# An attention key tile between the value and the query tiles, and a later request for 40 of the triangular systems, in a fused encoder block on eight cores

## The chip, the cores and the metric

The kernel runs as one program on all 8 cores (two dies of four) of one Trainium2 chip. The metric is the device time, in microseconds, from the start of an execution to the end of its slowest core. Times of engines come from one profiled execution and are those of its slowest core, core 2, counted from that core's first instruction.

## The reference

One encoder layer over two groups of tokens (1024 and 256), width 1024. The normalised input is multiplied by one wide matrix; from the product come two branches, whose gated sum goes through an output matrix, an MLP and a last gated addition.

```python
u = rms_norm(h, norm_mix)
proj = u @ w_in
dn_qkv, dn_z, dn_b, dn_a, at_q, at_k, at_v, gate_dn, gate_at = split_cols(proj, IN_SPLITS)
qkv = jax.nn.silu(centred_depthwise_conv(dn_qkv, dn_conv_w))       # five taps along the tokens
dq, dk_, dv_ = split_cols(qkv, ...)                                # 4 + 4 + 8 heads of 128
dq, dk_ = repeat(l2_norm(dq)), repeat(l2_norm(dk_))
o_fwd = gated_delta_chunked(dq, dk_, dv_, g[:, :, 0], beta[:, :, 0])   # per chunk of 64 tokens a
o_bwd = flip(gated_delta_chunked(flip(dq), ...))                       # unit lower triangular solve
y_dn = (rms_norm(o_fwd + o_bwd, dn_out_norm) * silu(dn_z)) @ w_dn_branch
aq, ak = rope(rms_norm(at_q, q_norm)), rope(rms_norm(at_k, k_norm))
y_at = block_attention(aq, ak, at_v) @ w_attn_branch
merged = sigmoid(gate_dn) * y_dn + sigmoid(gate_at) * y_at
h = h + merged @ w_o            # then the MLP and the gated per-layer embedding
```

## The kernel before

Each core works through five phases, each closed by a barrier of its engines: a wide phase (0 to 344.2 us on core 2), an own phase (to 406.3), attention (to about 539), the delta rule (to about 654) and a tail.

**The wide phase** (`phase_wide`, line 387) computes the column tiles of `w_in` that are needed for all tokens, 128 columns at a time; `TILES_A` (line 81) is their order: one tile for beta and decay (ab), four key tiles (k), eight value tiles (v), four query tiles (q), two attention key tiles (ak) and two attention value tiles (av). `Q_AT`, 17, is the number of the first attention key tile. TensorE multiplies each tile but those of the queries in three passes of split numbers (`ring.high` and `ring.low`, lines 256 and 261, make the high and low parts on ScalarE and VectorE); a query tile is one pass, only over the core's own tokens (line 629). After its product a convolved tile goes through ScalarE's copy (line 694), VectorE's taps (line 891: 24 instructions for a value or key tile, 4 for a query), and ScalarE's Silu (lines 771, 772, and 754 for a query). Then come transposes on TensorE ("turn", line 586) and ScalarE's copy of them (line 720).

The small TensorE work is laid between the matmuls by hand: `wide_pieces` (line 325) gives every piece a step, eight steps (`KT`) to a tile. "decay", "rows" and "scores" are the work on one chunk of 64 tokens; `chunk_slot` (line 317) says in which tile each of the 21 chunks lies, and VectorE's scores (line 963) and GpSimd's masking follow it. "qones" are the sums of the queries' squares, which `root_queries` on ScalarE and `scale_queries` on VectorE turn into the queries' scale. A value tile's transposes lie two tiles behind it, those of the last two in the second query tile and in the first attention key tile.

Weights for the split tiles go through two stage buffers, the next request being made when a split is done; `load_query` and `query_place` bring the query weights to two stage buffers and two free work tiles (ScalarE's queue, line 460ff). `load_early` and `EARLY_AT` request the first seven tiles of the own phase from ScalarE, in tiles 17 to 20, as buffers come free.

**The own phase** (`phase_own`, line 1133) computes the 16 tiles that are needed for the core's own tokens alone: eight attention query tiles and eight of the gate z, one pass each (line 1174). Its other work is the normalising and rotating of the attention keys and queries (lines 1181 to 1249; a rotation needs the halves swapped, which four DMAs for each of four parts do, line 1199, issued from ScalarE's queue) and VectorE's elimination in the 128 systems that fill its partitions (lines 1088, 1091, 1126). The 40 other systems are read to 120 partitions for GpSimd's elimination in the attention phase; the wait for them is at that elimination's start. SyncE issues the loads in program order: the attention mask's row to 65 partitions, the 128 systems, tables, weights of tiles 7 on, with the 40 other systems ahead of tile 9's:

```python
for J in range(len(stream.early), N_OWN + stream.slots):
    if J == 9:
        solver.load_rest(e, d_n, io["c_unit"])
        stored.own_chunks(e)
    if J == 14:
        e.dma_start(p_in[:, :, :], io["p"].rearrange("k p t -> p k t")).then_inc(stream.p_landed, 16)
    stream.load(e, J)
```

`load_rest` (line 1117) issues three DMAs of the same 40 systems (line 1119) and one of a unit matrix. The attention phase lets TensorE add the mask as a product of 65 rows and stores the inverses from SyncE (line 1329).

## Time and profile before

| | us |
|---|---|
| median of 3 runs | 892.31 (892.16 to 895.39) |
| the profiled execution | 891.28 |
| its slowest core's span (core 2) | 889.5 |
| spans of the eight cores | 876.8 to 889.5 |
| TensorE busy on core 2 | 809.6 (91%) |
| VectorE busy | 456.5 (51%) |
| ScalarE busy | 313.9 (35%) |
| GpSimd busy | 266.5 (30%) |

A row of a timeline gives the start, the length, the engine, the line, the operation, the tiles it writes and reads, and how many like instructions it sums. The square bracket is the idle time of the engine ahead of it and the engine, tile and line that ended it. PE is TensorE, DVE is VectorE, ACT is ScalarE, POOL is GpSimd, SP is SyncE; SPq and ACTq are the requests of DMAs by these engines. L12 is line 12.

### The profile page before, as it was taken

The numbers are of one execution on the slowest core, as the hardware profiler recorded it, in microseconds if no ns is written. First come the engines' busy times: TensorE is split into PE (matmuls) and PEld (weight loads), VectorE is DVE, ScalarE is ACT, GpSimd is POOL, SyncE is SP. The second block draws the span as 40 slices with busy tenths as digits, with TensorE's granted clock in tenths as the row PEclk, the third lists the DMA queues.
The fourth block names the chain that finished last, engine by engine and source line by source line (L and its number), as shares of the span: only waits on it lengthen the run. The fifth ranks groups of instructions, "written<-read, shape, count | busy, mean of one in ns | idle before, by whom it ended". The sixth has DMA issues, their size and how long they took to land. (4 is left out here: it accounts for less than half of the span.)

```text
span 889.5 us, 13936 instructions; the slowest of 8 cores (876.8 to 889.5 us)
## 1 busy us (share of the span) xinstructions
PE 809.6 (91%) x5493; PEld 728.5 (82%) x5493; DVE 456.5 (51%) x824; ACT 313.9 (35%) x493; POOL 266.5 (30%) x249
## 2 busy tenths in 40 slices
PE   4989999999959998858999987999999999999998
PEld 3878888788848776756777776778989999999998
DVE  6589985787762332764999914555442111110003
ACT  7548764443334212824445432312030221110012
POOL 5320121323412532006999804778400000000000
PEclk9999988888869998979999999999999999999999
DMA  8312332343334237988221273875127777777771
GB/s 239 82 48 56 92 87 65 74 77 90 89 89 132 79 87 183 267 263 223 87 87 64 74 181 89 214 175 135 43 69 218 228 198 229 221 230 224 228 219 51
DMA packets 81811, 124.31 MB, mean 140 GB/s; under 512 B 34198, under 2 KB 54633, under 8 KB 81371
## 3 DMA queue, kind: packets, MB, share of 16 engines
q1 hardware_dynamic: 72211, 95.19, 39.8%
q10 hardware_dynamic: 9536, 28.23, 10.9%
q8 instruction: 44, 0.72, 0.4%
q14 instruction: 20, 0.16, 0.1%
HBM read 105.68 MB, written 15.97 MB: 137 GB/s over the span
## 5 line engine op out<-in xcount | busy, mean ns | idle before, releaser
L891 DVE SCALAR_TENSOR_TENSOR w_shared<-wd_acc,ct_taps,w_shared 128x171 f32<-128x171 f32 x288 | 118.3, 479 | 5.0 <-ACT w_shared L694 4.0
L637 PE MATMUL psum<-u_hi,wa_hi 128*128 128x352 f32 (+1 forms) x408 | 103.7, 365 | 11.3 <-DVE wa_lo L261 11.3
L637 PEld LDWEIGHTS psum<-u_hi,wa_hi 128*128 128x128 f32 (+1 forms) x408 | 69.0, 197 | 34.8 <-issue 28.5
L637 PE MATMUL psum<-u_lo,wa_hi 128*128 128x352 f32 (+1 forms) x408 | 91.9, 336 | 0.0
L637 PE MATMUL psum<-u_hi,wa_lo 128*128 128x352 f32 (+1 forms) x408 | 91.8, 335 | 0.0
L637 PEld LDWEIGHTS psum<-u_lo,wa_hi 128*128 128x128 f32 (+1 forms) x408 | 71.9, 196 | 1.6
L637 PEld LDWEIGHTS psum<-u_hi,wa_lo 128*128 128x128 f32 (+1 forms) x408 | 72.0, 196 | 1.5
L1052 POOL TENSOR_TENSOR wd_system<-wd_decay,ct_strict 57x456 f32<-57x456 f32 x21 | 25.1, 1195 | 154.6 <-ACT wd_decay L734 80.9
L1091 POOL TENSOR_TENSOR sv_rest<-sv_rest,sv_work 120x210 f32<-120x210 f32 (+43 forms) x56 | 48.8, 872 | 4.4
L1091 DVE TENSOR_TENSOR sv_mats<-sv_mats,sv_work 128x55 f32<-128x55 f32 (+27 forms) x55 | 48.7, 885 | 1.9
L1088 DVE TENSOR_TENSOR sv_work<-sv_mats 128x55 f32<-128x55 f32 (+27 forms) x55 | 48.3, 879 | 1.4
L1900 PE MATMUL psum<-tl_mlp_in,w_shared 128*128 128x172 f32 x320 | 47.6, 309 | 0.0
L1088 POOL TENSOR_TENSOR sv_work<-sv_rest,sv_mats 120x210 f32<-120x210 f32 (+43 forms) x56 | 46.3, 826 | 4.3
L1900 PE MATMUL psum<-tl_mid,w_shared 128*128 128x172 f32 x320 | 47.5, 309 | 0.0
L1900 PEld LDWEIGHTS psum<-tl_mlp_in,w_shared 128*128 128x128 f32 x320 | 46.9, 190 | 0.0
L1900 PEld LDWEIGHTS psum<-tl_mid,w_shared 128*128 128x128 f32 x320 | 46.9, 190 | 0.0
L1987 DVE TENSOR_TENSOR tl_mid<-psum,tl_positive 128x172 f32<-128x172 f32 x32 | 10.8, 337 | 66.6 <-ACT tl_positive L1942 66.6
L963 DVE TENSOR_TENSOR wd_score<-psum,dn_neg_beta 57x456 f32<-57x456 f32 x21 | 13.1, 625 | 60.2 <-PE psum L609 33.3
L1174 PE MATMUL psum<-u_own,w_shared 128*128 128x172 f32 x160 | 28.2, 341 | 14.1 <-DMA w_shared<-in_weights 9.9
L1656 POOL TENSOR_TENSOR dl_decayed_state<-dl_state,dn_whole 128x1024 f32<-128x1024 f32 x18 | 34.1, 1896 | 19.6 <-DVE dl_state L1777 19.6
L1174 PEld LDWEIGHTS psum<-u_own,w_shared 128*128 128x128 f32 x160 | 27.5, 215 | 15.2 <-DMA w_shared<-in_weights 10.5
L1777 DVE TENSOR_TENSOR dl_state<-dl_decayed_state,psum 128x512 f32<-128x512 f32 x36 | 23.6, 685 | 30.0 <-PE psum L1725 30.0
(283 smaller groups left out, 1566.7 us busy)
## 6 DMA issues: line engine op xcount, KB each, us to landing
w_shared<-in_weights SPq DMA_DIRECT2D x65, 512.0 KB, 4.6
w_stage<-in_weights SPq DMA_DIRECT2D x30, 512.0 KB, 4.7
w_stage<-in_weights ACTq DMA_DIRECT2D x21, 512.0 KB, 3.9
w_shared<-in_weights ACTq DMA_DIRECT2D x19, 512.0 KB, 4.3
wb_tiles<-in_weights SPq DMA_DIRECT2D x14, 512.0 KB, 4.5
dl_v<-dn_v SPq DMA_DIRECT2D x21, 256.0 KB, 4.5
dl_k<-dn_k ACTq DMA_DIRECT2D x34, 128.0 KB, 3.2
wd_kT<-in_x SPq DMA_DIRECT2D x8, 528.0 KB, 6.9
```

The costliest lines, as they stand in the source:

```text
L637: ins = e.matmul(acc_bank(t, b)[0:m, 0:SPAN], w[:, k, :], xs[:, k, b * SPAN:(b + 1) * SPAN], start=(k == 0 and n == 0), stop=(k == KT - 1 ...
L891: ins = e.scalar_tensor_tensor(own, acc_slot(t, sl, o) if is_query(t) else acc_of(sl, o), ct["taps"][:, conv_no(t), sl, PAD + o:PAD + o + ...
L963: ins = e.tensor_tensor(by_pair(SC[:, i % 2, :]), sc, nb, ALU.mult)
L1052: e.tensor_tensor(by_head(EM[0:CH, i % 2, :]), by_head(E[:, i % 2, :]), ct["strict"][0:CH, :].unsqueeze(1).to_broadcast([CH, VH, CH]), ALU ...
L1088: self.steps.then(self.eng.tensor_tensor(prod, self.inv[:, 0:rows, col:col + 1].to_broadcast([n_p, rows, cols]), self.mats[:, col:col + 1, ...
L1091: ins = self.eng.tensor_tensor(own, own, prod, ALU.add)
L1174: ins = e.matmul(core.ps[t % 4][:, 0:OWN], w[:, k, :], u_own[:, k, PAD:PAD + OWN], start=(k == 0), stop=(k == KT - 1))
L1656: e.tensor_tensor(by_head(decayed[:, k % 2, :], DK), by_head(state(k)[:, :], DK), own, ALU.mult).then_inc(S.dl_decayed, 1)
L1777: e.tensor_tensor(by_place(state(k)[:, cols]), by_place(decayed[:, k % 2, cols]), s_banks(half), ALU.add).then_inc(S.dl_updated, 1)
L1900: ins = e.matmul(bank(t), w[:, k, :], x[:, KT * q + k, :], start=(k == 0 and q == 0), stop=(k == KT - 1 and q == last))
L1987: e.tensor_tensor(mid[:, j, :], bank(t), positive[:, j % 2, :], ALU.mult).then_inc(S.tl_mid, 1)
```

## The change

- `TILES_A`: the first attention key tile stands ahead of the four query tiles (tile 13), the second behind them (tile 18); the queries are tiles 14 to 17. `Q_AT` is now the second attention key tile, 18, `BEFORE_Q` the first, 13.
- Two of the three chunks that lay in tiles 17 and 18 now lie in the first attention key tile; the other and the core's own chunks keep their distance to the end. The transposes of the last two value tiles lie two tiles behind each, as the others: in the first attention key tile and in the first query tile. The sums of squares come earlier in the second attention key tile, and the queries' root and scale one tile earlier.
- The query weights go to four work tiles, none to the stage buffers, with a semaphore of their own for the third and the fourth. The queries use PSUM banks 0 to 3. The squares lie in `s[0]` in place of `s[1]`. ScalarE handles a query right after its copy. The first four tiles of the own phase are all requested in the second attention key tile.
- Own phase: the mask is requested ahead of tile 14's weights, to three rows in place of 65, after GpSimd has filled the tile with zeros; SyncE waits for that. The 40 other systems are requested ahead of tile 15's weights in place of tile 9's.

```diff
-TILES_A = [("ab", 0)] + [("k", j) for j in range(QKH)] + [("v", j) for j in range(VH)] + [("q", j) for j in range(QKH)] + [("ak", j) for j in range(AKV)] + [("av", j) for j in range(AKV)]
+TILES_A = [("ab", 0)] + [("k", j) for j in range(QKH)] + [("v", j) for j in range(VH)] + [("ak", 0)] + [("q", j) for j in range(QKH)] + [("ak", 1)] + [("av", j) for j in range(AKV)]
-Q_AT = 1 + QKH + VH + QKH
+Q_AT = 1 + QKH + VH + 1 + QKH
+BEFORE_Q = Q_AT - QKH - 1
...
-    return Q_AT + (i - n_first + 1) // 2 if i < n_all else Q_AT + 2 + (i - n_all) // 3
+    return (BEFORE_Q + (i - n_first) // 2 * (Q_AT - BEFORE_Q)) if i < n_all else Q_AT + 1 + (i - n_all) // 3
...
-                put(KT * {QKH + VH - 1: Q_AT - QKH + 1, QKH + VH: Q_AT}.get(t, t + 2) + 1 + 2 * c, "turn", t, c)
+                put(KT * (t + 2) + 1 + 2 * c, "turn", t, c)
...
-        put(KT * Q_AT + 6 + c, "qones", 0, c)
+        put(KT * Q_AT + 2 + c, "qones", 0, c)
...
-EARLY_AT = {Q_AT: (0, 3), Q_AT + 1: (1, 2), NA - 2: (4,), NA - 1: (5, 6)}
+EARLY_AT = {Q_AT: (0, 1, 2, 3), NA - 2: (4,), NA - 1: (5, 6)}
...
-    q_bank = lambda t: core.ps[(3, 4, 5, 0)[TILES_A[t][1]]]
-    q_landed = core.sems("wd_q_landed")
+    q_bank = lambda t: core.ps[TILES_A[t][1]]
+    q_landed = core.sems("wd_q_landed", QKH - 1)
+    next_split = {t: t + 1 for t in range(1, BEFORE_Q)} | {BEFORE_Q + 1: BEFORE_Q + 1, Q_AT: BEFORE_Q + 2, Q_AT + 1: BEFORE_Q + 3}
+    next_load = {t: t + 2 for t in range(2, BEFORE_Q + 1)} | {BEFORE_Q + 2: BEFORE_Q + 3}
...
     def query_place(q):
-        return (ring.stage[:, 1, :], r[:, 0:D_MODEL], ring.stage[:, 0, :], sq[:, 0:D_MODEL])[q]
+        return (r[:, 0:D_MODEL], sq[:, 0:D_MODEL], s[1][:, 0:D_MODEL], acc[:, 0:D_MODEL])[q]
...
                     if 1 < t <= NA:
                         front(t - 1)
+                    if is_query(t - 1):
+                        activate_query(t - 1)
...
-                    if kind_of(t - 1) == "q":
-                        activate_query(t - 1)
-                    elif is_conv(t - 1):
+                    if t == BEFORE_Q:
+                        load_query(e, 2)
+                    if is_conv(t - 1) and not is_query(t - 1):
                         activate(t - 1)
-                    if t == Q_AT + 1:
+                    if t == BEFORE_Q:
+                        load_query(e, 3)
+                    if t == Q_AT:
                         root_queries()
...
-                        taps(t - 1, beside)
+                        taps(t - 1, [] if is_query(t - 1) else beside)
...
-                e.dma_start(mask_in[:, :], io["c_keymask"][0].partition_broadcast(MASK_ROWS)).then_inc(stream.mask_landed, 16)
                 stored.systems(e)
                 solver.load_wide(e, d_n)
...
-                    if J == 9:
+                    if J == 15:
                         solver.load_rest(e, d_n, io["c_unit"])
                         stored.own_chunks(e)
                     if J == 14:
                         e.dma_start(p_in[:, :, :], io["p"].rearrange("k p t -> p k t")).then_inc(stream.p_landed, 16)
+                        e.wait_ge(S.ow_mask_blank, 1)
+                        e.dma_start(mask_in[0:MASK_ROWS:32, :], io["c_keymask"][0].partition_broadcast(3)).then_inc(stream.mask_landed, 16)
                     stream.load(e, J)
...
             @block.gpsimd
             def _(e):
+                e.memset(mask_in[:, :], 0.0).then_inc(S.ow_mask_blank, 1)
                 delta.blank(e)
```

## Rows read from the trace of the kernel before

**Rows 1.** Spans of the cores: span and mean granted TensorE clock.
```profile
core 2: 889.5 us, clock 0.946
```

**Rows 2.** Busy time by stretch; PEclk is the granted clock, then DMA share, GB/s.
```profile
217.60:237.10 19.50, 18.77 (x105) 15.84 (x104) 14.89 (x27) 7.73 (x11) 6.80 (x6) 0.81 0.42 102
...
344.20:406.00 61.80, 48.02 (x276) 44.97 (x276) 34.02 (x49) 29.79 (x40) 3.64 (x10) 0.87 0.91 253
```

**Rows 3.** TensorE's timeline, wide phase: start, length, line, count, [idle before it <-releaser].
```profile
254.83 0.79 PE L586 MATMUL psum<-ct_ident,w_shared 128*121 128x128 f32 x2 [11.47 <-ACT wd_tk L720]
...
256.79 4.62 PE L629 MATMUL psum<-u_own,w_stage 128*128 128x176 f32 x16
261.24 3.06 PE L629 MATMUL psum<-u_own,w_shared 128*128 128x176 f32 x16
263.98 0.86 PE L637 MATMUL psum<-u_hi,wa_hi 128*128 128x352 f32 x3
...
279.69 0.81 PE L574 MATMUL psum<-w_shared,ct_ones 128*128 128x342 f32 x2 [1.30 <-ACT w_shared L758]
...
282.10 0.90 PE L637 MATMUL psum<-u_hi,wa_hi 128*128 128x352 f32 x3
...
297.65 0.64 PE L637 MATMUL psum<-u_hi,wa_hi 128*128 128x352 f32 x3
```

**Rows 4.** VectorE's timeline, wide phase, the same columns.
```profile
235.44 0.62 DVE L963 TENSOR_TENSOR wd_score<-psum,dn_neg_beta 57x456 f32<-57x456 f32 x1 [2.03 <-PE psum L609]
...
239.84 12.54 DVE L891 SCALAR_TENSOR_TENSOR w_shared<-wd_acc,ct_taps,w_shared 128x171 f32<-128x171 f32 x24 [1.29 <-ACT w_shared L694]
...
257.53 1.69 DVE L891 SCALAR_TENSOR_TENSOR w_shared<-psum,ct_taps,w_shared 128x171 f32<-128x171 f32 x4 [1.67 <-ACT w_shared L694]
```

**Rows 5.** ScalarE's timeline, wide phase, the same columns.
```profile
252.41 0.35 ACT L771 ACTIVATE w_shared<-w_shared 128x171 f32<-128x171 f32 x1 [12.60 <-DVE w_shared L891]
```

**Rows 6.** TensorE's timeline, own phase and the start of the next.
```profile
376.13 1.42 PE L1181 MATMUL psum<-ow_sq,ct_ones 128*128 128x342 f32 x4 [1.06 <-ACT ow_sq L1192]
387.47 11.09 PE L1174 MATMUL psum<-u_own,w_shared 128*128 128x172 f32 x64 [9.92 <-DMA w_shared<-in_weights]
...
406.36 0.62 PE L1344 MATMUL psum<-ct_ident,av_raw 128*114 128x128 f32 x4 [0.80 <-PEq L1151]
```

**Rows 7.** SyncE's timeline of DMA requests, own phase.
```profile
351.75 1.72 SPq L1119 DMA_DIRECT2D sv_mats<-dn_systems  x3
...
370.43 7.16 SPq L297 DMA_DIRECT2D w_stage<-in_weights  x1
377.63 3.09 SPq L297 DMA_DIRECT2D wb_tiles<-in_weights  x1
```

**Rows 8.** VectorE's timeline, own phase.
```profile
359.82 0.11 DVE L1126 MEMSET sv_mats<- 128x57 f32 x1 [15.86 <-DMA sv_mats<-dn_systems]
...
383.28 0.87 DVE L1245 TENSOR_TENSOR ow_swap_queries<-ow_swap_queries,ow_sin 128x684 f32<-128x684 f32 x1 [3.79 <-DMA ow_swap_queries<-queries]
...
390.90 0.87 DVE L1245 TENSOR_TENSOR ow_swap_queries<-ow_swap_queries,ow_sin 128x684 f32<-128x684 f32 x1
...
396.24 0.87 DVE L1249 TENSOR_TENSOR queries<-queries,ow_r 128x684 f32<-128x684 f32 x1 [2.78 <-ACT ow_r L1209]
...
402.72 0.83 DVE L1091 TENSOR_TENSOR sv_mats<-sv_mats,sv_work 128x640 f32<-128x640 f32 x1
```

**Rows 9.** Landing times of the first four swapped query pieces, requested at 367 to 370.
```profile
DMA to landing us min/median/max: 9.4/10.5/14.1
```

**Rows 10.** Landing times of the second four, requested at 377.0 to 378.8.
```profile
DMA to landing us min/median/max: 7.0/7.3/8.3
```

**Rows 11.** Landing time of the weights requested at 377.63, tile 15.
```profile
DMA to landing us min/median/max: 17.9/17.9/17.9
```

**Rows 12.** GpSimd's last elimination step and SyncE's stores behind it, attention phase.
```profile
509.95 0.24 POOL L1091 TENSOR_TENSOR sv_rest<-sv_rest,sv_work 120x19 f32<-120x19 f32 x1
...
525.47 5.75 SPq L1329 DMA_DIRECT2D dn_inverses<-sv_rest  x3
```

More of the change, by code:

```diff
@@ L451, in acc_empty @@
         elif TILES_A[t][1] in (0, QKH - 1):
-            acc_taken(e, t - 2 if TILES_A[t][1] == 0 else Q_AT - QKH - 1)
+            acc_taken(e, BEFORE_Q if TILES_A[t][1] else BEFORE_Q - 1)
     def product_done(e, t):
@@ L573, in small @@
                         w = Q_ALL // 2
-                        ins = e.matmul(bank[:, 0:w], ct["ones"][:, :], s[1][:, c * w:(c + 1) * w], start=True, stop=True)
+                        ins = e.matmul(bank[:, 0:w], ct["ones"][:, :], s[0][:, c * w:(c + 1) * w], start=True, stop=True)
                     elif kind == "turn":
@@ L666, in _ @@
                     acc_empty(e, t)
-                    if t == Q_AT - QKH:
+                    if t == BEFORE_Q + 1:
                         e.wait_ge(S.hd_own_done, 1)
@@ L818, in _ @@
                 for t in range(1, SLOTS_A + 1):
-                    if ring.slots < t + 1 < NA and not is_query(t + 1):
-                        ring.high(e, split_no(t + 1))
+                    if t in next_split and next_split[t] > ring.slots:
+                        ring.high(e, next_split[t])
                     if 1 < t <= NA:
                         front(t - 1)
+                    if is_query(t - 1):
+                        activate_query(t - 1)
                     take(KT * t - 1)
                     take(KT * t)
-                    if 1 < t < Q_AT - QKH - ring.stages or Q_AT <= t < NA - ring.stages:
-                        ring.load(e, split_no(t) + ring.stages)
-                    elif Q_AT - QKH - ring.stages <= t < Q_AT - QKH:
-                        for q in range(2):
-                            load_query(e, 2 * (t - Q_AT + QKH + ring.stages) + q)
-                    elif t in (Q_AT - QKH + 1, Q_AT - 1):
-                        q = t - 1 - (Q_AT - QKH)
-                        e.wait_ge(S.wd_q_used, q + 1)
-                        J = Q_AT - QKH + q // 2
-                        e.dma_start(ring.stage[:, J % 2, :], core.io["weights"][ring.tiles[J]]).then_inc(ring.landed[J % 2], 16)
+                    if t in next_load:
+                        ring.load(e, next_load[t])
+                    if t == BEFORE_Q - 1:
+                        load_query(e, 0)
+                        load_query(e, 1)
                     for k in range(1, 4):
@@ L996, in _ @@
                         scaled(t - 1)
-                    if ring.slots <= t + 1 < NA and not is_query(t + 1):
-                        ring.low(e, split_no(t + 1))
+                    if t in next_split:
+                        ring.low(e, next_split[t])
                     if t == 1:
@@ L1018, in _ @@
                         scores(i)
-                    if t == Q_AT + 1:
+                    if t == Q_AT:
                         scale_queries()
@@ L1135, in phase_own @@
     nc, io = core.nc, core.io
-    S = core.named("ow_tables", "ow_summed", "ow_logged", "ow_squared", "ow_gained", "ow_rooted", "ow_k_steps", "ow_scaled")
+    S = core.named("ow_mask_blank", "ow_tables", "ow_summed", "ow_logged", "ow_squared", "ow_gained", "ow_rooted", "ow_k_steps", "ow_scaled")
     own_free, swapped = core.sems("ow_free", 4), core.sems("ow_swapped", 2 * AKV)
```

22 lines of the change are left out of this document (12 added, 10 removed).

## The prediction

> **What bounds the kernel now.** I read the spans of all cores first: core 2 is the slowest, 889.5 us [rows 1]. The profiled execution took 891.28 us, 1.8 more than that span; the median of the runs shown is 892.31, 1.0 more again. I work on core 2 and add both. Four phases follow one another behind barriers, so a microsecond saved before a barrier shifts all that follows. The change touches two of them, the wide phase (to 344.2) and the own phase (344.2 to 406). There I read TensorE's timeline for its idle times, then the engine named as releaser.
>
> In the wide phase TensorE is the bound, at a granted clock of 0.81 [rows 2], but for one hole. It stands still for 11.47 us in the second query tile, and after it the clock is at half for a while: the sixteen matmuls of a query tile take 4.62 us where the next tile starts 2.74 us after the one at 261.24 [rows 3]. The releaser is ScalarE's copy of a transposed value tile. ScalarE was held by its own wait of 12.60 us [rows 5] for VectorE's taps of the last value tile, 12.54 us long [rows 4]. So: the four query tiles hold only some 11 us of TensorE work, and they come just when VectorE needs 12.5 us for the tile before them.
>
> In the own phase the hole is 9.92 us, at tile 9, whose weights have not landed [rows 6]. The request for the 40 other systems (351.75 on) stands ahead of them on SP's queue [rows 7]. VectorE is close behind as a second bound: its last instruction ends at 403.55, after waits for the swapped queries (3.79 us) and for a root (2.78 us) [rows 8]. The next phase begins at 406.36 [rows 6], after TensorE's last tile and its output copy.
>
> **Part 1, the order of the tiles.** From the end of the eighth value tile (237.1) to the first attention value tile (297.65) [rows 2, 3] it takes 60.6 us now. I lay out the new order from the same start.
>
> - The attention key tile comes first. It now carries two chunks and the transposes of the seventh value tile, as value tiles 5 to 8 did; the one before it took 19.5 us [rows 2]. So it ends at 256.6. VectorE's taps under it take 12.54 us from 239.84, plus a score of 0.6, and end at 252.9 [rows 4]. From their end to the first transpose it took 2.45 us on ScalarE (252.38 to 254.83 [rows 3, 4]); I take 2.9, with a table load ahead of the Silu, and the value tile is ready at 255.8. TensorE needs it for the first transpose inside the first query tile, at about 257. The hole is covered, with 1.2 us to spare. That is the cover: on a core at full clock the key tile is some 2 us shorter and up to a microsecond of wait comes back.
> - Four query tiles: 4 x 2.74 us, plus 1.6 us for the three transposes, would end at 269.2. Beside them ScalarE and VectorE handle each query in about 3.1 us: taps 1.69 [rows 4], three short steps of ScalarE at the 0.35 of the nearest row [rows 5], and 0.4 estimated for the handovers. The second attention key tile uses the third query's bank and waits for its taps, at 269.5. Nothing is lost here beyond 0.3 us; 12.9 us in all.
> - The second attention key tile took 15.55 us (282.1 to 297.65) [rows 3]. It loses one chunk (1.55 us) and gains the two sums of squares (0.7 us). ScalarE now finishes the fourth query before it takes the decay, and loads two tables; the scores wait for that. The nearest row is the present wait before the sums, 1.30 us [rows 3], which moves here. I take 1.3: 16.0 us, to 285.4. Ends: 0 and 3.
>
> The sum is 19.5 + 12.9 + 16.0 = 48.4, a gain of 12.2 us. Bounds: 14 if the key tile runs at the full-clock pace, 10.5 if the clock of 0.81 and a wait of 3 us hold. The weight requests that move on ScalarE's queue (four of query weights, the early ones of the own phase all in one tile) have at least 5 us until use and cost nothing; were one of them late, TensorE would wait for it at full length. The chunk pieces that leave the last tiles add up to the same work.
>
> **Part 2, the own phase.** The mask leaves the head of SP's queue, and three rows are fetched in place of 65. On VectorE's path the first wait ends at 359.82, for the 128 systems requested after the mask [rows 8]. What the mask costs there is not shown: at most the time that its 260 KB need at the 253 GB/s of this phase [rows 2], 1 us, up to twice that if its rows are slow. I take 2 us, ends 0 and 2. The memset on GpSimd lies in an idle time and is done long before SP's wait for it, behind which only SP's later requests stand.
>
> The 40 systems now stand ahead of tile 15's weights and not of tile 9's. Tiles 9 to 14 then have landed when TensorE comes: from 377.5, after the sums, seven tiles of 2.33 us end at 393.8. Tile 15 landed at 377.63 + 17.9 = 395.5 [rows 7, 11] with every one of these bytes ahead of it already; without the mask about 393.5. So TensorE ends at about 396, and the present hole goes but for 2 us.
>
> VectorE is then late next. Its wait for the second pair's swaps (the fourth rotation) decides. These four small transfers, issued by ScalarE from 377.0 on, took up to 8.3 us [rows 10]; the four before them, which ran beside the 40 systems, up to 14.1 us [rows 9]. Now the second four run beside them. From the last issue at 378.8 they land between 387.1 and 392.9. After that come the rotation and the last eliminations, 9.9 us: from 390.90 to 403.55 less the wait of 2.78 [rows 8], which is gone since the root is ready by 384. VectorE ends between 397.0 and 402.8 and the barrier takes 0.4. I take the late end, the row that ran beside the same transfer: 403.2 in place of 406.3, a gain of 3.1 us. Ends: 8.9, and 0, if the swaps need 3 us more than in that row, with more of the large rows still ahead of them.
>
> **After it.** The 40 systems reach GpSimd later. They need to be there at 403. Now they are there by 387.47 at the latest, 35.7 us after their request, since the weights behind them are [rows 6, 7]; requested behind tile 14's weights, at 370.4, or at 377.6 if that request again holds the queue for 7.16 us [rows 7], the same time would bring them at 406 to 413, so GpSimd may begin 3 to 10 us late. That costs nothing: its elimination, done at 510.2, has 15.3 us until SP asks for it at 525.47 [rows 12].
>
> **Sum.** 12.2 + 3.1 = 15.3 us. Core 2: 874.2; the execution 876.0; on the median 877.0.
>
> **The rivals.**
>
> The swaps pass quickly. If ScalarE's small transfers are not held by the large rows, VectorE ends at 397.0 and the phase gives 8.9: 12.2 + 8.9 = 21.1, 871.2 us. For it: the first four were only 5.8 us slower than the second four, though megabytes lay ahead on SP's queue [rows 9, 10]. Against it: they were slower. The Trainium skill, page "DMA: Bandwidth & Descriptors", section "Queues, rings and completion order", states that an engine takes turns between the queues it has work for, packet by packet; by that rule the swaps would overtake the backlog, and it is this rival. The two landings bear it out by half.
>
> The clock. The tiles up to the hole ran at 0.81, the later ones at full clock, and this core's mean is 0.946 [rows 1, 2]. If the shorter hole lets the 0.81 last to the end of the wide phase, the 55 us left lose about what a tile with two chunks does now: 19.5 us at 0.81, less 1.6 for transposes and 0.7 for a wait, against 15.55 at full clock, 11%, up to 6 us: 883.
>
> The hole only moves. If the value tile's transposes wait as before, in the first query tile, part 1 gives nothing but the table wait: some 889. Against it is the finish at 255.8 above.
>
> Slower than before. The 40 systems come late, GpSimd starts its elimination late, and SP's wait for it sets the end of the attention phase. It costs nothing up to 15.3 us after that phase begins, and one for one beyond; to eat the 15.3 us gained too, they must land at 434, 56 to 63 us after their request. From there on the kernel is slower than 892. Against it: 35.7 us at most now.
>
> **How the numbers follow.** Forecast 0.58, own range 873 to 880; quick swaps 0.22 (868 to 873); clock 0.12 (879 to 885); hole moves 0.05 (886 to 892); late systems 0.03. The range 868 to 884 leaves out the last two and the ends of the others. A measurement here tells 0.5%, 4.5 us, from no change: under 887.8 is faster, 0.92; within, 0.05; slower 0.03.
>
> **What would show it.** In the wide phase: no wait of over 2 us in the query tiles, the first attention value tile 12 us sooner after the eighth value tile. In the own phase: no long wait at tile 9, a wait of a few microseconds at most at tile 15, VectorE's fourth rotation behind a wait for swapped queries of 2 to 7 us, and VectorE last at the barrier. GpSimd's first elimination at once after its memset. The forecast is wrong if the wide phase keeps a hole, if the half clock returns, or if TensorE and not VectorE ends the own phase.

## The result and the profile after

The changed kernel takes 0.9896 of the time before (95% interval 0.9871 to 0.9920): 885.69 us, median of 8 runs, against 894.67 for the kernel before over the same session. On the 892.31 of the forecast that is a gain of 9.3 us (7.1 to 11.5). Forecast were 15.3 and a range that ended at 884; the time lies 1.7 us outside it. The direction was right, the size was not. (On the forecast's own base, 892.31, the ratio gives 883.0, near the end of the range.)

The profiled execution took 888.50 us, above the median, so its phases show less gain than the runs do. The mean of the eight cores' spans tells how much less. It is 884.3 us in the profiled execution before and 879.3 in the one after, a gain of 5.0. Over the runs it is 876.2 for the changed kernel (six runs, the profiled one the longest) and 889.0 to 891.1 for the kernel before in four later sessions of 10 to 18 runs; with the difference of those sessions' medians (895.54 to 901.04 for 894.67) taken off, that is a gain of 8.5 to 12. Executions in which the cores of a die show a lower clock and take some per cent longer are left out of every ratio and of these means. So the kernel before was profiled in a quick execution and the changed one in a long one, and a few microseconds between the two in one phase need not come from the change.

The slowest core is another one now: cores 0 and 1 have the low clock that cores 2 and 3 had before [rows 1]. The spans of all cores:

```profile
core 0: 886.7 us, clock 0.945
...
core 2: 877.6 us, clock 0.971
```

To compare phases I take all eight cores, from TensorE's first matmul in a phase to its first in the next; the wide phase counts from the start of the eighth value tile, behind which the order differs. Means over the cores in us, and for before and after the slowest core's in brackets:

| | rest of wide | own | attention | delta | ratio to before |
|---|---|---|---|---|---|
| before | 124.9 (127.1) | 60.6 (61.7) | 136.5 (134.3) | 114.4 | |
| after | 116.6 (117.3) | 59.8 (58.6) | 140.1 (142.8) | 114.4 | 0.9896 |
| forecast, change | -12.2 | -3.1 | 0 | 0 | 0.983 |
| measured, change | -8.3 (-9.8) | -0.8 (-3.1) | +3.6 (+8.5) | 0 | |

The tail takes 235.1 us in both. So the wide phase brought less than forecast, the own phase next to nothing on the mean, and the attention phase, whose code is the same, gave back 3.6, in this pair of executions.

**Wide phase.** TensorE's timeline on core 0, from the end of the eighth value tile at 237.63:

```profile
237.63 0.71 PE L642 MATMUL psum<-u_hi,wa_hi 128*128 128x352 f32 x3
...
257.06 0.89 PE L634 MATMUL psum<-u_own,w_shared 128*128 128x176 f32 x4
...
272.75 0.72 PE L642 MATMUL psum<-u_hi,wa_hi 128*128 128x352 f32 x3 [2.51 <-DVE w_shared L895]
...
279.95 0.63 PE L614 MATMUL psum<-wd_kT 128*57 128x57 f32 x8 [0.95 <-ACT wd_decay L739]
...
288.46 0.65 PE L642 MATMUL psum<-u_hi,wa_hi 128*128 128x352 f32 x3
```

The first attention key tile takes 19.4 us (forecast 19.5), the query tiles with the wait behind them 15.7 (12.9), the second key tile 15.7 (16.0): 50.8 in place of 48.4. The hole of 11.47 us [rows 3] is gone. What is new is the wait of 2.51 us for the third query's taps. On the eight cores it is 1.0 to 4.7 us, 2.9 on the mean, and on three of them TensorE goes on at half speed behind it; core 2, where the granted clock is 0.50 from 264 to 266 us:

```profile
263.75 1.22 PE L642 MATMUL psum<-u_hi,wa_hi 128*128 128x352 f32 x3 [3.24 <-DVE w_shared L895]
```

ScalarE's timeline shows where that query chain lost its time:

```profile
253.18 0.33 ACTq L476 DMA_DIRECT2D w_shared<-in_weights  x1
...
253.69 1.40 ACTq L476 DMA_DIRECT2D wd_acc<-in_weights  x1
...
264.30 0.38 ACT L725 ACTIVATE wd_tk<-psum 121x256 f32<-121x256 f32 x1 [3.94 <-DMA dn_v<-wd_tk]
...
264.74 0.39 ACT L699 ACTIVATE w_shared<-psum,ct_taps 128x171 f32<-128x171 f32 x1
```

The copy of the last transposes needs one of three buffers back (line 725) and waits 3.94 us for its store; the first query's copy stands behind it. That store and the one before it left while ScalarE requested two tiles of query weights (253.18, 253.69). Landing times of the stores requested from 250 to 256:

```profile
DMA to landing us min/median/max: 6.7/8.3/9.9
```

The four stores from 245 to 249.6, ahead of those requests, took 2.4 to 2.5 us. That the weights slowed the later ones is argued from this; no run moved the weights.

**Own phase.** VectorE and then TensorE, with the start of the attention phase:

```profile
347.67 0.11 DVE L1130 MEMSET sv_mats<- 128x57 f32 x1 [12.92 <-DMA sv_mats<-dn_systems]
...
383.67 0.87 DVE L1251 TENSOR_TENSOR ow_swap_queries<-ow_swap_queries,ow_sin 128x684 f32<-128x684 f32 x1 [8.71 <-DMA ow_swap_queries<-queries]
...
392.74 0.82 DVE L1095 TENSOR_TENSOR sv_mats<-sv_mats,sv_work 128x640 f32<-128x640 f32 x1
```

```profile
385.72 4.95 PE L1179 MATMUL psum<-u_own,wb_tiles 128*128 128x172 f32 x16 [3.72 <-DMA wb_tiles<-in_weights]
394.11 0.62 PE L1350 MATMUL psum<-ct_ident,av_raw 128*114 128x128 f32 x4 [3.44 <-PEq L1155]
395.51 3.77 PE L1376 MATMUL psum<-ak_raw,queries 128*114 128x342 f32 x6 [0.79 <-ACT at_mask_row L1470]
```

The first wait, for the 128 systems, ends 12.2 us after the phase began here and ended at 15.2 on core 2 before [rows 8]; on the mean of the cores it ends at 14.7 after and 13.4 before, so it did not get shorter. The hole of 9.92 us at tile 9 [rows 6] is gone, and VectorE waits 8.71 us for the second pair's swaps where it had none. It ends last, at 393.6. TensorE waits for it, 3.44 us, and the first scores of the attention phase take 3.77 us. In the kernel before, where TensorE had been last, its timeline has for them:

```profile
407.77 1.98 PE L1370 MATMUL psum<-ak_raw,queries 128*114 128x342 f32 x6 [0.78 <-ACT at_mask_row L1464]
```

Half the speed, TensorE's lower level (1.2 GHz for 2.4). The granted clock of the first 14 us of the attention phase (the 0.76 and the 1.00 behind the busy times), after and before:

```profile
394.00:408.00 14.00, 12.99 (x55) 8.77 (x56) 2.05 (x3) 5.83 (x11) 11.81 (x29) 0.76 0.82 214
```

```profile
406.00:420.00 14.00, 11.69 (x61) 7.69 (x61) 4.58 (x7) 7.64 (x14) 11.72 (x27) 1.00 0.99 263
```

The swaps' landing times (requests from 367 to 371), where [rows 10] had 7.0/7.3/8.3:

```profile
DMA to landing us min/median/max: 8.8/12.1/14.3
```

**The end of the attention phase.** SyncE's requests and TensorE's first instruction of the delta phase, after:

```profile
504.24 0.33 SPq L1329 DMA_DIRECT2D dn_inverses<-sv_mats  x1
509.69 5.29 SPq L1576 DMA_DIRECT2D dl_u<-dn_inverses  x8
515.02 4.83 SPq L1335 DMA_DIRECT2D dn_inverses<-sv_rest  x3
```

```profile
536.90 2.03 PE L1687 MATMUL psum<-dl_ub,dl_k 121*128 121x121 f32 x8 [10.17 <-POOL dl_ub L1655]
```

The same two views before (the last store is in [rows 12]):

```profile
514.18 0.32 SPq L1323 DMA_DIRECT2D dn_inverses<-sv_mats  x1
519.53 5.89 SPq L1570 DMA_DIRECT2D dl_u<-dn_inverses  x8
```

```profile
540.64 1.96 PE L1681 MATMUL psum<-dl_ub,dl_k 121*128 121x121 f32 x8 [4.94 <-POOL dl_ub L1649]
```

In both kernels TensorE stands still here (4.94 and 10.17 us) until SyncE has stored VectorE's 128 inverses, loaded the first and stored GpSimd's 40, and the barrier opens. From the request of the first store to the delta phase it is 26.5 us before and 32.7 after on these cores; on the mean of the cores 28.7 and 31.0. VectorE's elimination, which the first store waits for, ends at 107.8 us of the attention phase before and at 109.0 after. 1.2 and 2.3 make up the 3.6. The 1.2 stands on every core: the first scores take 2.93 to 3.77 us on the eight cores after, 1.98 on all eight before. The 2.3 does not stand as firmly: in ten kernels with the stores in this order the mean of that stretch lies between 27.7 and 32.7, and the kernel before has the third shortest.

### The profile page after: what moved, and what is told of

It is laid out like the page before. It is cut to its first block and busy times, and to the rows that moved or that the text cites. A ratio compares the mean times of both kernels' runs of the same rounds, so it can differ in the third digit from the quotient of the medians.

```text
span 886.7 us, 13938 instructions; the slowest of 8 cores (873.7 to 886.7 us)
## 1 busy us (share of the span) xinstructions
PE 813.1 (92%) x5493; PEld 730.2 (82%) x5493; DVE 454.8 (51%) x824; ACT 315.4 (36%) x494; POOL 265.4 (30%) x250
## 5 line engine op out<-in xcount | busy, mean ns | idle before, releaser
L642 PE MATMUL psum<-u_hi,wa_hi 128*128 128x352 f32 (+1 forms) x408 | 103.7, 365 | 13.5 <-DVE wa_lo L261 11.0
L1095 POOL TENSOR_TENSOR sv_rest<-sv_rest,sv_work 120x210 f32<-120x210 f32 (+43 forms) x56 | 48.4, 864 | 4.4
L1971 DVE TENSOR_TENSOR tl_tmp<-psum,tl_inv 128x172 f32<-128x172 f32 x8 | 2.7, 338 | 68.9 <-PE psum L1906 68.9
L1033 POOL TENSOR_TENSOR wd_gsteps<-ct_tri,wd_g 57x456 f32<-57x456 f32 x21 | 20.9, 1001 | 54.3 <-DVE wd_g L950 54.3
```

Of the source, the lines that this page charges most:

```text
L642: ins = e.matmul(acc_bank(t, b)[0:m, 0:SPAN], w[:, k, :], xs[:, k, b * SPAN:(b + 1) * SPAN], start=(k == 0 and n == 0), stop=(k == KT - 1 ...
L1033: e.tensor_tensor(by_head(G[:, i % 3, :]), ct["tri"][0:CH, 0:1, :].to_broadcast([CH, VH, CH]), own, ALU.mult).then_inc(S.wd_g_ready, 1)
L1095: ins = self.eng.tensor_tensor(own, own, prod, ALU.add)
```

## The experiments

Two explanations of the longer attention phase in the trace stood against each other: the clock (TensorE starts it at half clock) and the stores (SyncE's chain became slower). The phases' means in us, read as above:

| run | rest of wide | own | attention | ratio to before (95%) |
|---|---|---|---|---|
| e1_order | 115.9 | 61.0 | 139.5 | 0.9921 (0.9883 to 0.9958) |
| e2_own | 124.9 | 60.2 | 141.4 | 0.9984 (0.9961 to 1.0007) |
| e12_mask_alone | 115.8 | 59.7 | 138.0 | 0.9901 (0.9868 to 0.9935) |
| e4_last_turn | 113.4 | 60.6 | 138.9 | 0.9874 (0.9838 to 0.9910) |
| e5_solve_first | 115.3 | 55.9 | 135.5 | 0.9861 (0.9841 to 0.9881) |
| e6_rest_behind | 115.6 | 60.4 | 138.1 | 0.9910 (0.9893 to 0.9927) |
| e3_rest_first | 117.0 | 59.3 | 133.5 | 0.9838 (0.9802 to 0.9873) |
| e7_before_rest_first | 126.4 | 60.5 | 137.6 | 0.9961 (0.9943 to 0.9978) |
| e10_rest_own_wait | 117.4 | 59.4 | 134.7 | 0.9848 (0.9825 to 0.9872) |
| e11_before_rest_own_wait | 125.8 | 60.9 | 137.2 | 0.9965 (0.9937 to 0.9993) |
| e13_long_rows | 115.8 | 59.0 | 132.3 | 0.9789 (0.9732 to 0.9846) |
| e14_before_long_rows | 125.0 | 62.4 | 131.1 | 0.9887 (0.9829 to 0.9946) |
| e15_two_edits | 113.1 | 57.7 | 136.1 | 0.9784 (0.9733 to 0.9834) |
| e16_three_edits | 113.3 | 53.3 | 140.0 | 0.9820 (0.9768 to 0.9872) |
| e9_four_edits | 112.6 | 56.9 | 137.0 | 0.9791 (0.9767 to 0.9815) |
| e8_combined | 114.0 | 54.4 | 135.9 | 0.9756 (0.9733 to 0.9779) |

**The change in parts.** The order of the tiles alone (`phase_own` as before):

> Only the order of the tiles is changed, the own phase is that of before. In the profile of the changed kernel the wide phase was 9.8 us shorter (slowest core to slowest core) and the attention phase 8.6 us longer. Clock theory (the attention phase is longer because TensorE waited 3.4 us at the barrier for VectorE and starts at half clock): here TensorE ends the own phase, so the attention phase keeps its 134 to 139 us and the kernel gains the full 9 to 10 us, 883 to 885. Store theory (the end of the attention phase hangs on SyncE's stores and loads of the inverses, whose small packets became slower because the cores now run closer together): the attention phase is 3 to 5 us longer here too, and the kernel gains only 5 to 6 us, 887 to 889.

The own phase alone (the rest as before):

> Only the own phase is changed (mask and request of the 40 systems), the order of the tiles is that of before. Own phase some 58.6 us in place of 60.6 on the mean of the cores. Clock theory: TensorE waits some 3 us at the barrier, the attention phase starts at half clock, its first scores take 3.8 in place of 2.0 us, VectorE's elimination ends some 2 us later, and the kernel gains 0 to 1 us. Store theory: the own phase's gain of 2 to 3 us shows in full, since the cores stand to each other as before.

The order gives 0.8%, the own phase nothing that can be told from no change. With the order alone TensorE ends the own phase, and VectorE's elimination ends at 107.8 on the mean, as before: no clock loss; the attention phase is 3.0 longer all the same. With the own phase alone it ends at 108.7, and the phase is 4.9 longer. Neither theory is enough alone.

The runs show no such loss. With the order alone the mean of the cores' spans is 880.3 us for 889.4 in the same session, 9.1 less, and the wide phase alone gained 9.0 in the trace; with the own phase alone it is 887.5, 1.9 less. An attention phase longer by 3.0 and 4.9 does not fit these. What the traces compare with is one quick execution of the kernel before.

Of the own phase only the mask (the order changed, too):

```diff
-                    if J == 15:
+                    if J == 9:
                         solver.load_rest(e, d_n, io["c_unit"])
```

> The changed kernel with the 40 systems requested ahead of tile 9's weights, as before; of the own phase only the mask is changed. It shows what of the own phase is due to the mask. VectorE's first wait (for the 128 systems) ended 15.2 us after the phase began in the kernel before and 12.2 in the changed one. If the mask alone does that: 12 to 12.5 here too; if the 40 systems took part: 13.5 to 15. TensorE has its wait of some 10 us at tile 9 again and ends the phase at 60 us; time as with the order of the tiles alone, 886 to 889.

The own phase takes 59.7 us, as with both edits (59.8), against 61.0 without the mask's. In these executions the mask's edit is worth 1.3 us, and the later request of the 40 systems nothing. That the mask does it through VectorE's first wait, as forecast, is not shown: on the mean of the cores that wait ends 13.5 us into the phase here and 15.0 with the order alone, but 13.4 in the kernel before, mask and all. On core 4, the slowest of this run, TensorE has its hole back, and it ends last, so the scores start at full clock:

```profile
374.64 11.84 PE L1179 MATMUL psum<-u_own,w_shared 128*128 128x172 f32 x64 [5.56 <-DMA w_shared<-in_weights]
394.29 0.62 PE L1350 MATMUL psum<-ct_ident,av_raw 128*114 128x128 f32 x4 [0.81 <-PEq L1155]
395.69 1.98 PE L1376 MATMUL psum<-ak_raw,queries 128*114 128x342 f32 x6 [0.78 <-ACT at_mask_row L1470]
```

**The wait in the wide phase.**

```diff
-                put(KT * (t + 2) + 1 + 2 * c, "turn", t, c)
+                put(KT * (t + 2) + 1 + 2 * c + (4 if t == QKH + VH and c == TURNS - 1 else 0), "turn", t, c)
```

> The changed kernel, with the last value tile's third group of transposes one query tile later. In the changed kernel ScalarE waits 3.94 us for the store of a transposed tile ahead of the first query's copy, and TensorE then waits 2.5 us ahead of the second attention key tile. Theory that this copy delays the chain of queries: the first query is copied some 3 us sooner, the wait ahead of the second attention key tile falls from 2.5 to under 0.5 us, and the kernel is 2 to 2.5 us faster than the changed one, 882 to 883.5. Rival (ScalarE and VectorE need 2.9 us for each query, and TensorE catches up with them anyway): the wait stays over 2 us and the time is the same.

On core 7, the slowest of this run, ScalarE copies the first query ahead of the last transposes, without a wait for a store, and TensorE's wait falls to 1.05 us:

```profile
254.62 0.40 ACT L699 ACTIVATE w_shared<-psum,ct_taps 128x171 f32<-128x171 f32 x1 [0.66 <-PE psum L634]
...
257.60 0.38 ACT L725 ACTIVATE wd_tk<-psum 121x256 f32<-121x256 f32 x1
```

```profile
263.07 0.72 PE L642 MATMUL psum<-u_hi,wa_hi 128*128 128x352 f32 x3 [1.05 <-DVE w_shared L895]
```

The wide phase is 3.2 us shorter than in the changed kernel, 11.5 shorter than before: with that wait gone the forecast's 12.2 is nearly there. The ratio, 0.9874 for 0.9896, lies on the expected side, but the two intervals overlap: the traces carry this verdict. TensorE's wait is 1.05 to 1.25 us on all eight cores, and the five runs with this edit have a wide phase of 112.6 to 114.0 us, the eight with the new order without it 115.3 to 117.4.

**The wait in the own phase.** The elimination steps ahead of the fourth rotation:

```diff
-                solver.wide.advance(SOLVE_EARLY)
+                solver.wide.advance(3 * SOLVE_EARLY)
                 rotation(3)
-                solver.wide.advance(2 * SOLVE_EARLY)
```

> The changed kernel, with VectorE's last elimination steps of the own phase (five columns, some 6 us) ahead of the fourth rotation in place of behind it, where VectorE waits 8.7 us for the swapped queries. Theory that this wait sets the end of the own phase: VectorE ends some 6 us sooner, TensorE's last tile ends the phase (own phase 55 to 57 us in place of 58 to 60), TensorE does not wait at the barrier, its first scores of the attention phase take 2.0 in place of 3.8 us where they were slow, VectorE's elimination ends at 107.8 us into the attention phase in place of 109; 3 to 4 us faster than the changed kernel on the mean of the cores. Rival (the swaps land when the weights of tile 15 land, so TensorE is as late): the own phase keeps its 59 us, no gain.

Own phase 55.9, and VectorE's elimination ends at 107.6 to 108.0 on all cores. On core 5, the slowest of this run, VectorE and TensorE:

```profile
382.96 0.87 DVE L1251 TENSOR_TENSOR ow_swap_queries<-ow_swap_queries,ow_sin 128x684 f32<-128x684 f32 x1 [2.71 <-DMA ow_swap_queries<-queries]
```

```profile
385.23 4.95 PE L1179 MATMUL psum<-u_own,wb_tiles 128*128 128x172 f32 x16 [4.80 <-DMA wb_tiles<-in_weights]
390.95 0.62 PE L1349 MATMUL psum<-ct_ident,av_raw 128*114 128x128 f32 x4 [0.77 <-PEq L1155]
392.36 1.98 PE L1375 MATMUL psum<-ak_raw,queries 128*114 128x342 f32 x6 [0.78 <-ACT at_mask_row L1469]
```

So the wait for the swaps did end the own phase, and on seven of the eight cores the scores are at full clock again, as TensorE is last. The 40 systems behind tile 15's weights:

```diff
-                    if J == 15:
+                    if J == 16:
```

> The changed kernel, with the request of the 40 systems behind tile 15's weights in place of ahead of them. Theory that the 40 systems hold tile 15: its wait of 3.7 us and the half clock behind it go, TensorE ends 5 us sooner. If VectorE's wait for the swapped queries is due to the 40 systems alone, it stays (they are still requested ahead of the swaps or beside them), VectorE ends the own phase as before and the time is the same within 1 us, with TensorE waiting 8 us at the barrier; if the swaps land sooner, the own phase gets up to 3 us shorter.

TensorE (core 7) has no wait at tile 15, ends 10 us early and waits at the barrier; VectorE's wait for the swaps is no shorter:

```profile
382.09 2.50 PE L1179 MATMUL psum<-u_own,wb_tiles 128*128 128x172 f32 x16
395.05 1.07 PE L1350 MATMUL psum<-ct_ident,av_raw 128*114 128x128 f32 x4 [10.46 <-PEq L1155]
396.46 3.77 PE L1376 MATMUL psum<-ak_raw,queries 128*114 128x342 f32 x6 [0.34 <-ACT at_mask_row L1470]
```

```profile
384.61 0.87 DVE L1251 TENSOR_TENSOR ow_swap_queries<-ow_swap_queries,ow_sin 128x684 f32<-128x684 f32 x1 [9.56 <-DMA ow_swap_queries<-queries]
```

**The stores at the end of attention.** GpSimd's 40 inverses stored first:

```diff
+                e.wait_ge(solver.S.sv_rest_done, 1)
+                for q in range(SPLIT):
+                    e.dma_start(d_u[WIDE_SYS:SYSTEMS, 0:CH, :].rearrange("m (r q) c -> q m r c", q=SPLIT)[q], solver.rest[q * REST_SYS:(q + 1) * REST_SYS, :, :]).then_inc(S.at_u_stored, 16)
                 e.wait_ge(solver.S.sv_wide_done, 1)
                 e.dma_start(d_u[0:WIDE_SYS, 0:CH, :], solver.mats[:, :, :]).then_inc(S.at_u_stored, 16)
-                e.wait_ge(S.at_u_stored, 16)
+                e.wait_ge(S.at_u_stored, 16 * (1 + SPLIT))
                 for k in range(DEEP):
                     delta.load_inverses(e, k)
-                e.wait_ge(solver.S.sv_rest_done, 1)
-                for q in range(SPLIT):
...
-                e.wait_ge(S.at_u_stored, 16 * (1 + SPLIT))
```

> The changed kernel, with SyncE storing GpSimd's 40 inverses (ready some 7 us sooner) ahead of VectorE's 128, so that only one store and the loads follow VectorE's elimination. Store theory: the attention phase ends with TensorE's and ScalarE's last work, at 129 to 133 us plus 1.3, in place of 137 to 143; the kernel is 5 to 8 us faster than the changed one, 876 to 880. Clock theory: the stores only fill a wait for something else, 0 to 1 us.

> The kernel before, with SyncE storing GpSimd's 40 inverses ahead of VectorE's 128. The attention phase of the kernel before took 134 to 139 us, TensorE's work in it ended at 127 to 131. Store theory: SyncE's chain ended the attention phase before the change too, so this alone gives 3 to 5 us: 888 to 890, attention 131 to 133 us on most cores. Prediction's view (the stores have slack, the attention phase ends with TensorE): no gain, 893.

The attention phase falls to 133.5 in the changed kernel, but not in the kernel before (137.6), whose runs gain a little (0.9961) where the profile shows nothing. The loads now wait for both stores, so both were run again with a semaphore for each (`at_r_stored` for the 40, waited for at the end):

> The changed kernel, 40 inverses stored first and with a semaphore of their own, so that the loads of the inverses wait for the store of the 128 alone. With one semaphore for both stores the loads were issued 125 to 129 us into the attention phase, 17 to 20 us after the store of the 128. Theory that the store of the 40 takes 13 to 23 us from its request wherever it stands and that only what hangs on it counts: the loads are issued at 114 to 116, the attention phase ends with TensorE at 130 to 132 us on all cores, 7 to 8 us less than in the changed kernel on their mean; about 877 to 878, ratio near 0.981. Rival (the stores of both, side by side, slow each other): the store of the 128 takes over 12 us in place of 5.5, the attention phase keeps 133 us or more.

> The kernel before with the same two edits of SyncE's stores. If the attention phase of the kernel before was already ended by the store of the 40 inverses (it ended at 134 to 139 us, TensorE at 127 to 131), it ends at 130 to 132 here, and the kernel is 4 to 6 us faster than before: 888, ratio 0.994. If the stores only became the bound with the change, nothing: 893.

No better: 134.7 and 137.2. SyncE's timeline of the first of these, core 0:

```profile
491.47 2.53 SPq L1330 DMA_DIRECT2D dn_inverses<-sv_rest  x3
496.12 1.18 SPq L1332 DMA_DIRECT2D dn_inverses<-sv_mats  x1
516.16 5.23 SPq L1576 DMA_DIRECT2D dl_u<-dn_inverses  x8
```

Behind the 40, the store of the 128 holds the loads for 20.0 us (516.16 less 496.12) where it took 5.45 ahead of them (509.69 less 504.24): the rival of the expectation. Where the slow store stands matters less than that it is there. So its rows were changed:

```diff
-                for q in range(SPLIT):
-                    e.dma_start(d_u[WIDE_SYS:SYSTEMS, 0:CH, :].rearrange("m (r q) c -> q m r c", q=SPLIT)[q], solver.rest[q * REST_SYS:(q + 1) * REST_SYS, :, :]).then_inc(S.at_u_stored, 16)
-                e.wait_ge(S.at_u_stored, 16 * (1 + SPLIT))
+                e.dma_start(d_u[WIDE_SYS:SYSTEMS, 0:CH, :], solver.mats[0:REST_SYS, :, :]).then_inc(S.at_u_stored, 16)
+                e.wait_ge(S.at_u_stored, 32)
```

> The changed kernel, with SyncE's store of GpSimd's 40 inverses left out; in its place 40 of VectorE's are written to the same rows as one request, so that part of the result is not the reference's. The bytes are nearly the same (520 KB for 508), but in 40 rows of 13 KB in place of 2280 of 228 bytes. Theory that the 2280 short rows set the end of the attention phase: it ends with TensorE, at 130 to 133 us on every core (mean 140.1 in the changed kernel), whether its neighbour runs in step or not; about 877, ratio 0.981. Rival (the loads of the inverses, also short rows, are as slow): over 136 on cores in step.

> The kernel before with the same edit (the store of the 40 inverses left out, 40 others written to their rows in one request of long rows). If the short rows ended the attention phase before the change too: it takes 130 to 132 us in place of 136.5 on the mean of the cores, and the time is 888 or less, ratio 0.994. Together with the same edit on the changed kernel it shows what of the changed kernel's longer attention phase (3.6 us on the mean) is due to this store: all of it but the 1 us of the half clock, if both end at 130 to 132.

Both kernels leave GpSimd's 40 inverses unstored and write 40 of VectorE's in their place, so their results are not the reference's. With long rows the phase takes 131.1 us (before) and 132.3 (after), and TensorE's last wait is 1.84 or 1.85 us on all sixteen cores: this store is what ends the attention phase in both kernels. The edit changes the length of the rows together with the number of requests (one for three) and the partitions read (40 for 120); which of them counts is not separated. In the traces the store costs 5.4 us before (136.5 less 131.1) and 7.8 after (140.1 less 132.3); the 1.2 that is left between the two kernels goes with the half clock (VectorE's elimination ends at 107.7 and 108.8).

That the change made the store dearer is not shown. Had the store taken back 2.4 us of the gain, the change would be worth more with long rows than with short ones. In the runs it is worth 7.3 us with long rows (882.82 for 890.12) and 9.3 with short ones; the intervals with long rows are wide (0.9732 to 0.9846, 0.9829 to 0.9946). Core 6 of the run on the changed kernel, SyncE and TensorE:

```profile
499.80 0.32 SPq L1329 DMA_DIRECT2D dn_inverses<-sv_mats  x1
505.35 5.29 SPq L1575 DMA_DIRECT2D dl_u<-dn_inverses  x8
510.68 0.54 SPq L1334 DMA_DIRECT2D dn_inverses<-sv_mats  x1
```

```profile
523.12 1.12 PE L1686 MATMUL psum<-dl_ub,dl_k 121*128 121x121 f32 x8 [1.84 <-POOL dl_ub L1654]
```

TensorE's last wait is 1.84 us, where it was 10.17.

**Together.** Four combinations: e15 has the edits of e4 and e5; e16 those and e6's; e9 those of e4 and e5 with the stores as in e10; e8 those of e4, e5 and e6 with the stores as in e3.

> The changed kernel with the last transposes one query tile later and the elimination steps ahead of the fourth rotation; the stores as in the changed kernel. If these two gains (3.2 us in the wide phase, 3.9 in the own phase, and the full clock at the start of the attention phase) add up: 876 to 878, ratio near 0.980, the same as with the 40 inverses stored first. If the store order helps beside them: 879 to 881.

> As the run with two edits, and the 40 systems requested behind tile 15's weights. TensorE then ends its tiles 4 to 7 us ahead of VectorE's fourth rotation and starts the attention phase at half clock: own phase 54 to 55 us in place of 56, attention 2 us longer; the time is that of the run with two edits within 1.5 us. If the earlier request matters more than the clock: 2 to 3 us less.

> The changed kernel with three waits taken out together: the 40 inverses stored first with a semaphore of their own, the last transposes one query tile later, the elimination steps ahead of the fourth rotation. From the changed kernel's mean of the cores: wide phase 3 us less, own phase 4 us less, attention phase 8 to 9 us less, 15 in all; about 870, ratio 0.973 to 0.976. If the cores' attention phase is held by something else, as far as in the earlier run with one semaphore (135.9 us), 875.

> The changed kernel with four edits together: 40 inverses stored first, last transposes one query tile later, elimination steps ahead of the fourth rotation, 40 systems requested behind tile 15's weights. If each acts on its own wait, the gains add up: from 885 less 5 (stores), 2 to 3 (transposes), 3 to 5 (own phase): 872 to 876, a ratio to the kernel before near 0.976. If the own phase is held by the landing of the swapped queries alone, 877 to 879.

The gains of the wide and the own phase add up nearly (113.1 and 57.7, for 113.4 and 55.9 alone). e16 has the shortest own phase, 53.3, and of these four the longest attention, 140.0: TensorE waits at the barrier on every core, its first scores take 3.56 to 3.77 us, and VectorE's elimination ends at 109.4 us into the phase for 107.7 in e15. So 1.7 of the 3.9 between these two is the clock. The fastest is e8, 0.9756; it, e9 and e15 lie clear of the changed kernel's interval and so beat both kernels, e16 touches it. The intervals of e8, e9 and e15 overlap one another, so it is not shown that the order of the stores helps beside the other edits.

## Why the prediction was wrong, step by step

- **First attention key tile, the hole covered:** right. 19.4 us for 19.5. VectorE's taps ended at 253.5, 15.9 us after the tile's start (forecast 15.8), and the last value tile's transposes found it ready. The rival that the hole only moves fell.
- **Query tiles, "nothing is lost here beyond 0.3 us; 12.9 us in all":** the first step that failed, by 2.8 us: they took 15.7, with a wait of 2.51. The step priced ScalarE's work on each query, and left out that ScalarE first has to copy the last transposes, for which it needs a buffer that a store must free. The moved transposes issue DMAs, too; I counted their TensorE time alone. e4 showed the place: with the copy behind the first query, 3.2 us come back. The rest of the shortfall in the wide phase, 9.8 on the slowest cores for 8.3 on the mean, comes from working on core 2, which had the longest wide phase before (127.1, mean 124.9).
- **Second key tile:** right (15.7 for 16.0, a wait of 0.95 for 1.3).
- **The clock as a rival:** 0.81 did not last to the end of the wide phase: on core 0 the granted clock is 0.81 up to the wait and 1.00 in the second key tile. The half clock, named as a sign of being wrong, came behind the new wait on three cores and in the attention phase on all.
- **The mask, 2 us:** 1.3 between e12 and e1, within its ends, but not shown to come by the wait that the step names (see e12).
- **The own phase, 3.1:** the mechanism was as forecast: the hole at tile 9 goes, a smaller one stands at tile 15 (3.72 for 2), and the swaps become late on VectorE, by 8.71 where 2 to 7 was said; from their last request at 369.9 to 383.67 it is 13.8 us, the late row's 14.1. On the slowest cores the size fits to a tenth, and that is luck: 3.0 of it is the first wait for the 128 systems, 15.2 us into the phase on one core before and 12.2 on another after, which on the mean did not get shorter. On the mean of the cores the gain was 0.8: I took the gain from the core with nearly the longest own phase before (61.7, mean 60.6).
- **Quick swaps:** fell. By the rule that I cited (the Trainium skill, "DMA: Bandwidth & Descriptors", section "Queues, rings and completion order": an engine takes turns between its queues, packet by packet) they would have passed the large rows. They did pass some: the last landed by 383.67 us, ahead of tile 15's weights (385.72), which SyncE had requested 4 us earlier, at 363.28. But passing was not quick: 8.8 to 14.3 us for 7.0 to 8.3.
- **"After it", nothing lost in the attention phase:** the second step that failed. My own forecast put VectorE last at the barrier; then TensorE waits, and what a wait does to its clock stood in [rows 3], where the sixteen matmuls behind the hole took 4.62 us for 2.74. I did not carry that over: 1.2 us on the mean. The step also took the 15.3 us between GpSimd's end and SyncE's request at 525.47 [rows 12] for slack, without asking what ends the phase. SyncE's request was late because VectorE's inverses were; it was itself the end of the chain, and TensorE already waited for it. What that hole cost is open: the stretch is 2.3 us longer in this pair of executions, but the runs do not show the loss.
- **Late systems:** fell; GpSimd began 0.4 us into the attention phase on all cores.

In sum, on the mean of the cores: 12.2 became 8.3 in this pair of executions and 9.2 over all traces (the old order, five runs, 125.4 us; the new one, eight, 116.2); 3.1 became 0.8, or 1.4 over all traces (before its two edits, five runs, 61.1; with them and no other, six, 59.7); and 0 became a loss of 1.2 by the clock. 9.2 and 1.4 less 1.2 are 9.4, what the runs gained (9.3). The other 2.3 us of the longer attention phase have no place in that sum.

## What to carry to other kernels

A gain in one phase is worth what the next one leaves of it: look at what ends each later phase, and at the engine that will now stand idle at the barrier, ahead of claiming the sum. When a step is moved, its buffers and the stores that free them move along, and a wait that is taken from one engine is only a gain if no other engine waits for the same transfer. With eight cores a change is better summed on the mean of the cores and then set against the slowest. And one profiled execution is one draw: before a difference of a few microseconds in a phase is explained, the spans of all runs tell whether it is there.

## What was not expected of the hardware

The 2280 rows of 228 bytes took most of the last 13 to 23 us before the delta phase; 40 rows of 13 KB with nearly the same bytes, read from a third of the partitions in one request, cost nothing that shows.

How long that stretch is goes with how far off the neighbour is. In the ten kernels that have the stores in their first order (before, after, e1, e2, e4, e5, e6, e12, e15, e16) I took cores 0 and 1, 2 and 3, 4 and 5, 6 and 7 as pairs, the times counted from each core's own first instruction. Where both request their first store within 2 us of each other, it is 33.1 us from there to the delta phase (mean of 10 pairs); at 2 to 4 us apart 30.9 (12 pairs), at 4 to 6 us 27.9 (7), beyond that 27.8 (11). With the cores paired in three other ways (0 with 2, 3 or 4, and so on) those under 2 us and those beyond 4 differ by 1.4 to 2.2 us. Two cores of the run e1_order, the first 7.0 us from its neighbour, the second 1.1:

```profile
494.41 0.32 SPq L1327 DMA_DIRECT2D dn_inverses<-sv_mats  x1
```

```profile
519.14 2.03 PE L1685 MATMUL psum<-dl_ub,dl_k 121*128 121x121 f32 x8 [3.23 <-POOL dl_ub L1653]
```

```profile
499.64 0.32 SPq L1327 DMA_DIRECT2D dn_inverses<-sv_mats  x1
```

```profile
534.09 2.04 PE L1685 MATMUL psum<-dl_ub,dl_k 121*128 121x121 f32 x8 [13.26 <-POOL dl_ub L1653]
```

24.7 us on core 2, 34.5 on core 6. The Trainium skill, page "HBM Reference", section "Specifications (TRN2)", says that the two cores of a pair share one memory domain's bandwidth. That a pair counts agrees with these rows; that bandwidth is what runs short does not follow from them. Core 6 moved 66 GB/s in its stretch (the last number), where the own phase moved 253 [rows 2], with its DMA engines 75% busy:

```profile
512.00:534.00 22.00, 7.93 (x61) 7.30 (x61) 0.90 (x1) 2.94 (x8) 1.04 (x1) 0.75 0.75 66
```

In the kernel before the pairs were 1.2, 4.9, 0.9 and 5.5 us apart, in the changed one 1.6, 1.9, 3.7 and 3.5, which goes with the longer stretch. Whether the change itself brings neighbours closer, or this was one execution's chance, is open: no run moved one core against its neighbour.
